# The router's work moved into the attention output projection, and the last expert's product by halves

### What does this kernel compute?

```python
mix = mla_attention(h, ...)                      # ends in o @ w_o, o (256, 8 heads * 128)
h = layer_norm(ALPHA * h + mix, g, b)
logits = h @ w_router + b_router                 # (256, 8)
top_val, top_idx = top_k(logits, 2)
top_w = softmax(top_val)
gates = one_hot(top_idx) weighted by top_w       # (256, 8)
out = 0
for e in range(8):
    out = out + gates[:, e:e + 1] * ((silu(h @ w_gate[e]) * (h @ w_up[e])) @ w_down[e])
h = layer_norm(ALPHA * h + out, g, b)            # the output
```

### What does the change do?

The projection does all eight heads of token tile 0 first, then those of tile 1, and between the heads of tile 1 it turns tile 0 to channels and makes its logits. The router works by token tile, with tokens as the stationary side and the high and low router weights side by side (16 columns), so that nothing has to be turned back; VectorE ranks each tile by itself. The slot products take both tiles at once, and VectorE adds the carry. The gate weights are made behind the one-hot table of the first gather; the gather releases its first half of the channels early. ScalarE, not VectorE, makes the scaled rows `moe_acc`, and ahead of the ranks. The two free credits for `y_e` are given before GpSimd waits for its transfers. The last down step of each item runs by output halves (f outside, unit j inside), so the last `y_e` is scaled in halves; the last one-hot table comes from the row numbers, without transposes; the last scatter, sums and statistics go by halves.

```diff
@@ -127,7 +127,8 @@
         conv_wb = sb("conv_wb", [P, NM, 5])
         gains = sb("gains", [P, MX + 2 + 3])
         rows = sb("rows", [P, 3 * NH + NE + HR])
-        wrt_hi, wrt_lo = sb("wrt_hi", [P, KD, NE], F32R), sb("wrt_lo", [P, KD, NE], F32R)
+        wrt = sb("wrt", [P, KD, 2 * NE], F32R)
+        wrt_hi, wrt_lo = wrt[:, :, 0:NE], wrt[:, :, NE:2 * NE]
         pos_i = sb("pos_i", [P, NT], I32)
         dt_bias, a_log, d_skip = (rows[:, k * NH:(k + 1) * NH] for k in range(3))
         b_rt = rows[:, 3 * NH:3 * NH + NE]
...
@@ -500,15 +500,15 @@
                    allow_small_or_imprecise_dtypes=True).then_inc(row_init, 1)
             for r0, t in ((0, 0), (P, 1), (SEQ, 0)):
                 g.dma_start(h_rows[r0:r0 + P, :], h_tok[:, t, :]).then_inc(rows_out, 16)
-            pool.wait_ge(moe_zero, 1)
+            g.sem_inc(y_e_free, 2)
             for r0, t in ((0, 0), (P, 1), (SEQ, 0)):
+                pool.wait_ge(moe_zero, t + 1)
                 g.dma_start(acc_rows[r0:r0 + P, :], moe_acc[:, t, :]).then_inc(rows_out, 16)
             pool.wait_ge(route_done, 1)
             n_extra = pool.value_load(ctl[0:1, 0:1], min_val=0, max_val=MAX_EXTRA)
             n_next = pool.snap(n_extra + (NE - 1))
             pool.wait_ge(rows_out, 16 * 6)
             pool.wait_ge(row_init, 3)
-            g.sem_inc(y_e_free, 2)
             with pool.Fori(0, n_next) as i:
 
                 pool.wait_ge(m_rowc, i + 2)
@@ -923,7 +923,8 @@
             weighted_values(NA - 1)
 
             pe.wait_ge(o_done, NA)
-            for h, t in tile_by_tile(0, AH):
+            def mixer_rows(h, t):
+
                 if t == 0:
                     pe.wait_ge(*full(R_O + h))
                 for f in range(2):
@@ -933,19 +934,34 @@
                     last.then_inc(direct_used, 1)
                 elif h == AH - 1:
                     last.then_inc(tile0_mm, 1)
-            idle_products(3, 9)
-            for t in range(NT):
-                to_channel_major(t, 2)
-
-            turned(4, NE, (wrt_hi, wrt_lo), hT_done, 6 * NT - 1, 4).then_inc(rt_mmT, 1)
-            pe.wait_ge(rt_T_ready, 1)
-            turn_back(4, NE, logits_T).then_inc(rt_mm, 1)
-
-            idle_products(6, 5)
+
+            def router(t):
+
+                for k in range(KD):
+                    if k % 4 == 0:
+                        pe.wait_ge(hT_done, 2 * (2 * NT + t) + k // 4 + 1)
+                    mm(ps[:, 4 + t, 0:2 * NE], h_hi[:, k, tok(t)], wrt[:, k, :], start=(k == 0), stop=False)
+                    last = mm(ps[:, 4 + t, 0:NE], h_lo[:, k, tok(t)], wrt_hi[:, k, :], start=False, stop=(k == KD - 1))
+                last.then_inc(rt_mm, 1)
+
+            for h in range(AH):
+                mixer_rows(h, 0)
+            for h in range(4):
+                mixer_rows(h, 1)
+            to_channel_major(0, 2)
+            mixer_rows(4, 1)
+            mixer_rows(5, 1)
+            router(0)
+            mixer_rows(6, 1)
+            mixer_rows(7, 1)
+            idle_products(3, 12)
+            to_channel_major(1, 2)
+            router(1)
+            idle_products(6, 3)
             pe.wait_ge(chosen_done, 1)
-            mm(ps[:, 5, 0:NE], stri[:], chosen[:, 0, :], start=True, stop=True)
-            group(ps[:, 5, NE:2 * NE], [(stri[:], chosen[:, 1, :]), (ones[:], chosen[:, 0, :])])
-            mm(ps[:, 5, 2 * NE:3 * NE], ones[:], chosen_sum[:], start=True, stop=True).then_inc(pos_mm, 1)
+            mm(ps[:, 5, 2 * NE:4 * NE], stri[:], chosen[:].rearrange("p t e -> p (t e)"), start=True, stop=True)
+            mm(ps[:, 5, 4 * NE:6 * NE], ones[:], chosen[:].rearrange("p t e -> p (t e)"), start=True, stop=True)\
+                .then_inc(pos_mm, 1)
 
             def gather(i):
 
@@ -953,6 +969,8 @@
                 for k in range(KD):
                     last = group(ps[:, 2 + k // 4, (k % 4) * P:(k % 4 + 1) * P],
                                  [(h_tok[:, t, k * P:(k + 1) * P], pick[:, t, :]) for t in range(NT)])
+                    if k == 3:
+                        last.then_inc(gat_half, 1)
                 last.then_inc(m_gat, 1)
 
             def next_rows(i):
@@ -970,6 +988,7 @@
 
             idle_products(6, 3)
             gather(0)
+            pe.wait_ge(gates_done, 1)
             slot_rows(0)
             pe.wait_ge(route_done, 1)
             n_extra = pe.value_load(ctl[0:1, 0:1], min_val=0, max_val=MAX_EXTRA)
@@ -1027,16 +1046,22 @@
                 pe.wait_ge(x_e_ready, i + 1)
                 next_rows(i)
                 down_moe(NC - 2, (1,))
-                down_moe(NC - 1)
-
-            pe.wait_ge(last_pick, NT)
-            for t in range(NT):
-                last = tr(ps[:, 4, t * P:(t + 1) * P], pick[:, t, :], ident[:])
-            last.then_inc(last_tr, 1)
+                pe.wait_ge(m_hT, i * NC + NC)
+                for f in range(2):
+                    for j in range(DN):
+                        r = AT["dn", NC - 1, j]
+                        split_moe(r)
+                        last = three(ps[:, f, :], (hid_hi[:, (NC - 1) % 2, j, :], hid_lo[:, (NC - 1) % 2, j, :]),
+                                     part(S_MOE + r, f * 512, (f + 1) * 512), False, j == DN - 1)
+                        if f == 1:
+                            last.then_inc(parts_used, 1)
+                    if f == 0:
+                        last.then_inc(y_half, 1)
+
             pe.wait_ge(last_scat, 1)
-            pe.wait_ge(m_yec, n_items + 1)
-            for t in range(NT):
-                for f in range(2):
+            for f in range(2):
+                pe.wait_ge(y_last, f + 1)
+                for t in range(NT):
                     mm(ps[:, 2 * t + f, :], scat[:, t, :], y_e[:, f * 512:(f + 1) * 512], start=True, stop=True)\
                         .then_inc(m_sc, 1)
 
...
@@ -1278,24 +1303,31 @@
                     out_T(a - 2)
             out_T(AH * NT - 2)
             out_T(AH * NT - 1)
-            for r in range(EARLY):
+            for r in range(EARLY - 1):
                 high(R_MOE + r, S_MOE + r)
+            h_high(0, 2)
+            high(R_MOE + EARLY - 1, S_MOE + EARLY - 1)
+            h_high(1, 2)
+            act.wait_ge(ln_done, 2 * 3 * NT)
             for t in range(NT):
-                h_high(t, 2)
+                A(moe_acc[:, t, :], h_tok[:, t, :], ACT.Copy, scale=ALPHA).then_inc(moe_zero, 1)
 
             act.wait_ge(gap_done, 1)
             A(gap_e[:], gap[:], ACT.Exp).then_inc(gap_exp, 1)
 
-            def expert_rows_high(i):
-                act.wait_ge(m_gat, i + 1)
+            def expert_rows_high(i, gathered=None):
                 for b in range(2):
+                    if b == 0 and gathered is not None:
+                        act.wait_ge(gathered, 1)
+                    else:
+                        act.wait_ge(m_gat, i + 1)
                     A(h_hi[:, 4 * b:4 * b + 4, 0:P], ps[:, 2 + b, :].rearrange("p (k c) -> p k c", k=4), ACT.Copy)\
                         .then_inc(m_xehi, 1)
 
             act.wait_ge(route_done, 1)
             n_extra = act.value_load(ctl[0:1, 0:1], min_val=0, max_val=MAX_EXTRA)
             n_items = act.snap(n_extra + NE)
-            expert_rows_high(0)
+            expert_rows_high(0, gat_half)
             with act.Fori(0, n_items) as i:
                 def high_moe(r):
                     sem, n = full_moe(i, r)
@@ -1343,12 +1375,12 @@
                         expert_rows_high(i + 1)
                     high_moe(nxt[5])
 
-            act.wait_ge(parts_used, n_items * ITEM + S_MOE)
             act.wait_ge(y_e_free, n_items + 1)
             act.wait_ge(m_rowc, n_items + 1)
-            for f in range(2):
-                last = A(y_e[:, f * 512:(f + 1) * 512], ps[:, f, :], ACT.Copy, scale=row_tab[:, 0, 1:2])
-            last.then_inc(m_yec, 1)
+            act.wait_ge(y_half, n_items)
+            A(y_e[:, 0:512], ps[:, 0, :], ACT.Copy, scale=row_tab[:, 0, 1:2]).then_inc(y_last, 1)
+            act.wait_ge(parts_used, n_items * ITEM + S_MOE)
+            A(y_e[:, 512:D], ps[:, 1, :], ACT.Copy, scale=row_tab[:, 0, 1:2]).then_inc(y_last, 1)
 
 
         @block.vector
...
@@ -1686,50 +1718,48 @@
                 dve.wait_ge(exp_done, a + 1)
                 step(V.reciprocal(rinv[:, a:a + 1], psum_row[:, a:a + 1]))
                 TS(prob[:, a % 4, 0:nk], prob[:, a % 4, 0:nk], rinv[:, a:a + 1], None, ALU.mult).then_inc(prob_done, 1)
-            for r in range(EARLY):
+            for r in range(EARLY - 1):
                 low(R_MOE + r, S_MOE + r)
+            def route(t):
+
+                dve.wait_ge(rt_mm, t + 1)
+                step(TT(logits[:, t, :], ps[:, 4 + t, 0:NE], b_rt, ALU.add))
+                step(TT(logits[:, t, :], ps[:, 4 + t, NE:2 * NE], logits[:, t, :], ALU.add))
+                step(V.max(top_v[:, t, :], logits[:, t, :]))
+                step(V.max_index(top_i[:, t, :], top_v[:, t, :], logits[:, t, :]))
+                step(V.tensor_copy(top_f[:, t, :], top_i[:, t, 0:2]))
```

(123 more changed lines are left out.)

### What did one profiled run look like?

One profiled execution on the slowest core, in us unless ns is written; L12 is line 12 of the kernel. 1 busy time (PEld: TensorE's weight loads), 2 busy tenths in 40 slices (PEclk: granted clock), 3 DMA queues, 4 the chain that ended last, 5 costly groups with the idle time before them and its releaser, 6 DMA issues.

```text
span 1344.6 us, 19760 instructions
## 1 busy us (share of the span) xinstructions
PE 1293.4 (96%) x6123; PEld 1046.2 (78%) x6123; DVE 1061.3 (79%) x1420; ACT 907.7 (68%) x1268; POOL 65.3 (5%) x97
## 2 busy tenths in 40 slices
PE   7999899999998999899999999999999999999996
PEld 6997777788886864678888888888888888888884
DVE  6986875555556154699999999999999998998998
ACT  6668843444443351478888878888878888888784
POOL 4000101000000000100000000000000000000000
PEclk9999999999999999899999999999999999999999
DMA  9654343565544134599999999999999999999992
GB/s 352 235 175 151 117 177 135 188 219 188 187 148 147 34 141 130 204 375 383 340 397 379 340 406 372 351 404 364 348 408 359 367 388 351 385 380 340 411 384 97
DMA packets 104910, 378.46 MB, mean 281 GB/s; under 512 B 12176, under 2 KB 12432, under 8 KB 104224
## 3 DMA queue, kind: packets, MB, share of 16 engines
q1 hardware_dynamic: 101664, 366.30, 73.5%
q0 software_dynamic: 3200, 11.57, 3.2%
HBM read 369.93 MB, written 7.90 MB: 281 GB/s over the span
## 4 chain that ended last, share of the span: by engine, by line
PE 87%; DVE 6%; ACT 3%; issue 2%; DMA 1%; POOL 1%; POOLq 0%; SPq 0%; DVEq 0%; ACTq 0%
PE ps L562 26%; PE ps L564 26%; PE ps L563 25%; PE ps L549 3%; PE ps L930 2%; PE ps L994 2%; DVE w_lo L1374 1%; ACT w_hi L1053 1%; DMA raw<-w_xbc_dram 1%; ACT work L1112 1%; DVE h_lo L1565 1%; PE ps L962 1%; DVE bn L1539 0%; POOL pow_out_t L479 0%; DVE h_tok L1537 0%
## 5 line engine op out<-in xcount | busy, mean ns | idle before, releaser
L1796 DVE TENSOR_TENSOR w_lo<-raw,w_hi 128x1024 fp32r<-128x1024 f32 x528 | 634.9, 1222 | 61.3 <-ACT w_hi L1304 48.5
L1304 ACT ACTIVATE w_hi<-raw 128x1024 fp32r<-128x1024 f32 x528 | 555.5, 1060 | 101.9 <-PE ps L564 97.8
L562 PE MATMUL ps<-w_hi,h_hi 128*128 128x512 f32 (+1 forms) x976 | 392.0, 402 | 6.9 <-DVE h_lo L1565 4.5
L564 PE MATMUL ps<-w_hi,h_lo 128*128 128x512 f32 (+1 forms) x976 | 381.8, 391 | 0.0
L563 PE MATMUL ps<-w_lo,h_hi 128*128 128x512 f32 (+1 forms) x976 | 379.8, 389 | 0.0
L562 PEld LDWEIGHTS ps<-w_hi,h_hi 128*128 128x128 f32 x976 | 184.2, 189 | 42.8 <-DVE h_lo L1565 3.8
L564 PEld LDWEIGHTS ps<-w_hi,h_lo 128*128 128x128 f32 x976 | 183.8, 188 | 39.9
L563 PEld LDWEIGHTS ps<-w_lo,h_hi 128*128 128x128 f32 x976 | 184.7, 189 | 35.2
L562 PE MATMUL ps<-w_hi,hid_hi 128*128 128x512 f32 x440 | 175.7, 399 | 3.4 <-DVE hid_lo L1590 1.5
L1053 ACT ACTIVATE w_hi<-raw 128x1024 fp32r<-128x1024 f32 (+1 forms) x134 | 137.9, 1041 | 59.2 <-PE ps L564 52.6
L563 PE MATMUL ps<-w_lo,hid_hi 128*128 128x512 f32 x440 | 174.0, 396 | 0.0
(11 more groups left out here) (294 smaller groups left out, 1193.1 us busy)
## 6 DMA issues: line engine op xcount, KB each, us to landing
raw<-w_moe_gu_dram SPq DMA_DIRECT2D x356, 512.0 KB, 5.5
raw<-w_moe_dn_dram SPq DMA_DIRECT2D x176, 512.0 KB, 5.7
raw<-w_ffn_gu_dram SPq DMA_DIRECT2D x44, 512.0 KB, 4.6
raw<-w_xbc_dram SPq DMA_DIRECT2D x24, 512.0 KB, 9.6
raw<-w_ffn_dn_dram SPq DMA_DIRECT2D x22, 512.0 KB, 4.7
raw<-w_z_dram SPq DMA_DIRECT2D x16, 512.0 KB, 3.4
raw<-w_out_dram SPq DMA_DIRECT2D x16, 512.0 KB, 4.7
ln_gb<-ln_gb_dram SPq DMA_DIRECT2D x4, 1024.0 KB, 8.0
```

Of the source, the lines that this page charges most:

```text
L562: mm(outp, a[0], b[0], start=first, stop=False)
L564: return mm(outp, a[1], b[0], start=False, stop=last)
L1304: A(w_hi[:, (S_MOE + r) % NPART, :], unit(R_MOE + r), ACT.Copy).then_inc(hi_done, 1)
L1796: TT(w_lo[:, (S_MOE + r) % NPART, :], unit(R_MOE + r), w_hi[:, (S_MOE + r) % NPART, :].bitcast(F32), ALU.subtract)\
```

### How fast was the old version?

| | |
|---|---|
| time, median of 3 runs (lowest to highest) | 1346.64 us (1346.14 to 1347.6) |
| the profiled execution's own time | 1346.33 us |
| its span in the trace | 1344.6 us |
| TensorE matmul (PE) busy | 1293.4 us, 96% of the span |
| TensorE weight load (PEld) busy | 1046.2 us, 78% |
| VectorE (DVE) busy | 1061.3 us, 79% |
| ScalarE (ACT) busy | 907.7 us, 68% |
| GpSimd (POOL) busy | 65.3 us, 5% |
| mean granted TensorE clock | 0.989 of full speed |

### What did the forecast say?

TensorE was taken to bound the kernel except where it waits on chains of other engines, at most some 45 us. Gains of 2.3 + 1.2 + 1.3 = 4.8 us gave 1341.8 us, range 1338.8 to 1345.0.

### What happened to the run time?

Run time stayed within half a per cent, down by 0.22%.

The changed kernel takes 1344.12 us (median of 14 runs, 1342.07 to 1346.64) against 1347.09 us (14 runs, 1345.62 to 1349.59): ratio 0.9978, 95% interval 0.9970 to 0.9986, that is 3.0 us less (1.9 to 4.0). The profiled execution took 1346.45 us and has a span of 1344.7 us, no shorter than the one before; the single trace must therefore be read by stretches. Five landmarks cut it: the projection's first product, the first expert product, the first down product, the start of the last down product, and the span's end.

The account below looks back on a forecast made before the run.

Parts of the forecast that it names:

- The router inside the projection: From the projection's last product to the first expert's first product, a 25.0 us chain: 2.3 us gained net.
- The forecast delay of tile 1: Tile 0's normalisation, eight transposes and 16 logit products move before the projection's end, delaying tile 1 by about 2.9 us.
- The step that failed: Behind the logits, before the expert loop: first gather put near 551.3 us and the first expert's start near 556.8.
- the control word with the number of items: Behind the gates, before the first expert: becomes the tight wait, keeping the gain below the parts removed; no separate size.
- The first item: Ahead of `y_e`: ScalarE no longer waits 2.75 us for GpSimd's row transfers; TensorE felt about 1.2 us of that.
- The tail: At the end: scatter starts about 1.1 us earlier, VectorE's work behind it stays near 12 us; 1.3 us gained.
- the feared 11.2 us: Last down step of eight items: without slack in the split, 8 x 1.4 us lost, time 1353 us; slower given 0.06.

### Why was the prediction right in its range and too high in its sum?

The forecast was 4.8 us less; 3.0 us less (1.9 to 4.0) were measured. The main cause of the outcome is what was named: chains of work on the other engines, on which TensorE waits, became shorter on both sides of the expert loop, while the loop itself did not move. TensorE is busy for 739.2 of 740 us in it, and from the first to the last down product it took 753.41 us before and 753.28 to 753.46 in seven traces with the change or parts of it. By stretches the changed kernel gained 1.7 and 0.8 us (two traces) from the projection's first product to the first expert product, 1.3 us from there to the first down product, and 1.6 to 1.7 us behind the loop.

- **The router inside the projection: forecast 2.3 us, measured 1.7 and 0.8.** The forecast delay of tile 1 by 2.9 us was 2.7 us (from the projection's first product to tile 1's normalisation 30.51 us against 27.77), and the chain behind it shortened by 4.5 and 3.6 us. The forecast put 4.5 us from VectorE's last split of the normalised rows to the logits; in the kernel before it is 4.9 (4.5 reaches only to the turning back of the logits), and after the change it was 1.4 and 2.3, where about 2 were forecast. The step that failed is the time of the products that give each token its slot, and of the first gather behind them. Three dummy products, meant to fill TensorE's wait, ran at half clock (granted clock 0.50, 2.9 us instead of 1.5) and held the slot products back by 0.8 us after VectorE's choice; that was not in the sum. With them left out the slot products followed the choice by 0.06 us, and the stretch was 50.40 us, just the 2.3 us that were forecast. That this is exact is partly luck: the gather itself began later there than forecast (45.7 us after the projection's first product instead of 44.9). What held the first expert was, as the forecast said in words, the control word with the number of items: in all six traces with the new router the first expert product started 2.3 us after that word was ready. In the second trace of the changed kernel half clock also lay on tile 1's logit products, 0.9 us more.
- **The first item: forecast 1.2 us, measured 1.3, but not as told.** The forecast said that ScalarE would no longer wait to scale `y_e`, the expert's result, and that TensorE felt about 1.2 us of that wait, where the row ahead of the first down product shows 1.07. The long wait for GpSimd's transfers did go, and it mattered: with the scaled rows on VectorE and the credits behind the transfers put back, TensorE stood 8.96 us, and the time rose to 5.0 us over that of before. But ScalarE then waited 0.85 us for VectorE, which built overflow tables and loaded the control word ahead of the slot numbers, and TensorE still waited 0.44 us and then the same 1.07 us ahead of the first down product. Without these tables the stretch was 0.97 us shorter. What sets the first down product is the start of `y_e`: it came 9.25 to 9.28 us after it in seven of the eight traces, though TensorE's first 36 expert products took 9.68 us from the first to the last start before, where half clock lay on them, and 8.06 us after the change. So the stretch gained what `y_e` gained: it starts 3.89 us after the first expert product instead of 5.20. The match of 1.3 with 1.2 is luck as far as the waits of TensorE go.
- **The two together.** The first expert product is in neither kernel's chain of waits up to the first down product, so the line between these two terms is only a landmark. From the projection's first product to the first down product it was 67.19 us before and 64.14 and 65.06 after: 3.1 and 2.1 us less, where 2.3 + 1.2 = 3.5 were forecast.
- **The tail: forecast 1.3 us, measured 1.6.** The scatter began 1.15 us sooner after the last down product's start (0.73 us against 1.88), as forecast (1.1); VectorE's work behind it took 0.4 us less instead of about the same. With the changes to the tail alone, made to the kernel before, the ratio was 0.9989 (0.9980 to 0.9998). The Trainium skill, Perfetto Trace Analysis, section Optimizing Scalar/DVE Operations, says that where VectorE or ScalarE are not saturated but make gaps on other engines, breaking up instructions may let work end sooner. This case agrees: the first half of the last `y_e` was scaled from 1327.75 us on, while TensorE's last products ran to 1328.71 and beyond. But the scatter then waited last for VectorE's one-hot table (0.33 us), which no longer needs transposes; which of the two parts gave how much of the 1.15 us was not tested.
- **The last down step by halves in every item: the feared 11.2 us did not come.** The loop stretch is the same within 0.2 us with either order, so the split had the slack.
- **What the sum left out: the way to the projection varies.** The projection began between 505.8 and 511.4 us in eight traces, and with one and the same program at 511.1 and 508.0. TensorE's granted clock fell to 0.50 (1.2 of 2.4 GHz) in spells at different places; ahead of the projection their shortfall (one minus the clock, summed over time) was 6.8 to 11.9 us. The Trainium skill, TensorE: Matmul & The Clock Gate, section What's actually happening, says that the clock has these two levels and that the point of change differs from run to run; the traces agree (in the two of the one program spells lie between 12 and 20, 150 and 184, and 438 and 444 us, in the other trace between 150 and 176 us only). The later start of the projection is why the profiled span is 0.1 us longer after the change while the median is 3.0 us shorter.

The stretches sum to 4.6 and 3.8 us less in the two traces, the median to 3.0. Whether the remaining 0.8 to 1.6 us are chance, or the change starts the projection a little later, is not settled by the starts alone: two traces with the program of before ahead of the projection (506.4 and 507.8) and six with the changed one (505.8 to 511.4) do not tell it apart. Three of these traces have their spells in the same places (150 to 156 and 164 to 176 us): there the program of before began the projection at 507.8 and the changed one at 508.0 and 507.9. That makes 0.2 us of the change itself and leaves the rest to chance or to the places of the spells, which no run controlled.

### What carries over to other kernels?

When one wait on a path is removed, price the next one on the same path: here, once GpSimd's transfers came early, VectorE's queue held the path, and leaving its overflow tables out shortened the stretch by another 1.0 us. Count filler products as work: these three took 1.5 us at full clock and 2.9 us at half clock in one trace, and they stand ahead of whatever becomes ready early. A change of 0.2% on a kernel with half-clock spells is read by stretches between landmarks over several traces; the span of one trace said nothing here.

### What was not expected of the hardware?

- The same program reached the same instruction at 508.0 and at 511.1 us. The clock's shortfall ahead of it differs by more than that, 5.1 us (6.8 against 11.9), so not all of it was felt.
- From the control word's end on VectorE (559.65 + 0.17 us) to ScalarE's first use behind its own load of it (560.63) the trace shows 0.8 us, most of it in ScalarE's sequencer; VectorE's own load left it idle for 0.98 us.
- With the scaled rows and the credits put back TensorE stood from 567.85 to 576.81 us. Its granted clock was 1.00 up to 571 us, 0.50 from 572 to 580, and 1.00 again from 582 on. The clock thus fell inside the wait, and the half clock behind it cost 1.1 us: from `y_e` to the first down product it was 10.33 us instead of 9.27.
